# Expert loop with rounded weights in a ring of nine half chunks and a lead of four chunks

### Which function is being tuned?

```python
D_MODEL, D_EXPERT, N_EXPERTS, MOE_BLOCK = 1024, 1536, 16, 128

def expert_block(args):
    xb, e = args
    return (jax.nn.silu(xb @ w_g[e]) * (xb @ w_u[e])) @ w_d[e]

y_blk = lax.map(expert_block, (x_blk, block_e)).reshape(-1, d)
y = y_blk[dest].reshape(n_tok, TOP_K, d) * weight[..., None]
```

### Which lines change?

The high ring becomes one tile of nine half chunks (it held three whole chunks), and four chunks instead of three are prepared ahead of the loop and ahead of each block. A half waits for the use of the half nine places before it, instead of six. The low part of a chunk whose halves lie at the two ends of the ring is formed by two instructions. To make room, the output row shares the input row's page (the next input row is loaded after the last output row is stored), the product with up is written over the SiLU of the gate, and the output gain moves to another page and is loaded later. The raw ring stays at six chunks.

```diff
-HIGH_E = 3
+HIGH_E = 9
+LEAD_E = 4
-        ehigh = [parts_page(f"expert_high_{r}", 2 * r, CH * P) for r in range(HIGH_E)]
+        ehigh = parts_page("expert_high", 0, HIGH_E * KF)
-        xrow = page(8, D)
+        xrow = page(19, D)
         hs = page(11, 2, 512)
         yrow = page(19, D)
-        hh = page(41, 2, 512)
+        hh = hs
-        gate_moe = page(6, D)
+        gate_moe = page(41, D)
+        def high_part(half, n=1):
+            at = half % HIGH_E * KF
+            return ehigh[:, at:at + n * KF]
 # SyncE
-            sp.dma_start(gate_moe, scratch["gd"].partition_broadcast(P)).then_inc(S["gains_in"], 16)
             n_blocks = load_plan(sp)
             sp.wait_ge(S["rows_stored"], 16 * 2 * NTX)
+            sp.dma_start(gate_moe, scratch["gd"].partition_broadcast(P)).then_inc(S["gains_in"], 16)
...
                     if c == 8:
                         sp.wait_ge(S["turned_split"], i * 5 + 2)
+                        sp.wait_ge(S["y_stored"], i * 16 + 16)
 # ScalarE
-                nc.scalar.activation(ehigh[c % HIGH_E][:, at], ring_e[c % RING_E][:, at], ACT.Copy) \
+                nc.scalar.activation(high_part(2 * c + half), ring_e[c % RING_E][:, at], ACT.Copy) \
                     .then_inc(weights_high_e, 1)
-                            expert_high(c % CHUNKS_E, half, i * 2 * CHUNKS_E + (2 * c + half + 8),
+                            expert_high(c % CHUNKS_E, half, i * 2 * CHUNKS_E + (2 * c + half + (14 - HIGH_E)),
...
-                    act.wait_ge(S["h_made"], i * 3 + (n + 2 if n else 3))
...
-                high(3, 4)
+                high(4, 5)
                 gate(0)
-                high(5, 6, 7, 8)
+                high(6, 7, 8, 9)
                 gate(1)
-                high(9, 10)
+                high(10, 11)
                 turned_high(0)
-                high(11, 12)
+                high(12, 13)
                 gate(2)
-                high(13, 14)
+                high(14, 15)
                 turned_high(1)
...
-                high(15, 16)
+                high(16, 17)
                 turned_high(2)
-                high(17, 18, 19, 20)
+                high(18, 19, 20, 21)
 # VectorE
+                low, raw = elow[c % RING_E], ring_e[c % RING_E]
+                if 2 * c % HIGH_E == HIGH_E - 1:
+                    nc.vector.tensor_tensor(low[:, 0:KF], raw[:, 0:KF], high_part(2 * c).bitcast(F32), ALU.subtract)
+                    nc.vector.tensor_tensor(low[:, KF:], raw[:, KF:], high_part(2 * c + 1).bitcast(F32), ALU.subtract) \
+                        .then_inc(weights_split_e, 1)
+                else:
+                    nc.vector.tensor_tensor(low[:], raw, high_part(2 * c, 2).bitcast(F32), ALU.subtract) \
+                        .then_inc(weights_split_e, 1)
...
-                low(3, 4, 5, 6)
+                low(4, 5, 6, 7)
                 made(0)
-                low(7, 8, 9, 10)
+                low(8, 9, 10, 11)
                 made(1)
-                low(11)
+                low(12)
                 h_low(0)
-                low(12, 13, 14)
+                low(13, 14, 15)
                 made(2)
                 h_low(1)
...
-                low(15, 16)
+                low(16, 17)
                 h_low(2)
-                low(17, 18, 19, 20)
+                low(18, 19, 20, 21)
                 dve.wait_ge(S["y_stored"], i * 16 + 16)
```

More of the change, by code:

```diff
@@ L1372, in up_half @@
                         at = slice((kt % 4) * 512, (kt % 4 + 1) * 512)
-                        ins = three(ps[:], xhigh[:, kt, :], xlow[:, kt, :], ehigh[c % HIGH_E][:, at],
+                        within = slice((kt % 2) * 512, (kt % 2 + 1) * 512)
+                        ins = three(ps[:], xhigh[:, kt, :], xlow[:, kt, :], high_part(2 * c + kt % 4 // 2)[:, within],
                                     elow[c % RING_E][:, at], kt == 0, kt == KT - 1, kt % 2 == 0)
@@ L1402, in _ @@
                         at = slice((kt % 2) * D + n * 512, (kt % 2) * D + (n + 1) * 512)
-                        ins = three(down[n][:], hhigh[:, kt, :], hlow[:, kt, :], ehigh[c % HIGH_E][:, at],
+                        within = slice(n * 512, (n + 1) * 512)
+                        ins = three(down[n][:], hhigh[:, kt, :], hlow[:, kt, :], high_part(2 * c + kt % 2)[:, within],
                                     elow[c % RING_E][:, at], kt == 0, kt == FET - 1, n == 0)
@@ L1832, in expert_high @@
                 at = slice(half * D, (half + 1) * D)
-                nc.scalar.activation(ehigh[c % HIGH_E][:, at], ring_e[c % RING_E][:, at], ACT.Copy) \
+                nc.scalar.activation(high_part(2 * c + half), ring_e[c % RING_E][:, at], ACT.Copy) \
                     .then_inc(weights_high_e, 1)
-            for c in range(HIGH_E):
+            for c in range(LEAD_E):
                 for half in range(2):
@@ L1889, in _ @@
                         .then_inc(S["turned_high"], 1)
-                high(15, 16)
+                high(16, 17)
                 turned_high(2)
-                high(17, 18, 19, 20)
+                high(18, 19, 20, 21)
             act.wait_ge(S["y_stored"], n_blocks * 16 + 16)
-            for r in range(HIGH_E, RING_E):
+            for r in range(LEAD_E, RING_E):
                 act.wait_ge(weights_in_e[r], n_blocks * (16 * CHUNKS_E // RING_E) + 16)
@@ L2453, in expert_low @@
                 dve.wait_ge(weights_high_e, made)
-                nc.vector.tensor_tensor(elow[c % RING_E][:], ring_e[c % RING_E],
-                                        ehigh[c % HIGH_E][:].bitcast(F32), ALU.subtract).then_inc(weights_split_e, 1)
-            for c in range(HIGH_E):
+                low, raw = elow[c % RING_E], ring_e[c % RING_E]
[6 more added lines that the diff above has]
+                        .then_inc(weights_split_e, 1)
+            for c in range(LEAD_E):
                 expert_low(c, 2 * c + 2)
@@ L2534, in _ @@
             dve.sem_inc(S["h_made"], 3)
-            dve.wait_ge(S["gains_in"], 16)
             def turned_low(dst, high_part, ps, count, bank):
@@ L2547, in _ @@
                 turned_low(xlow[:, q, :], xhigh[:, q, :], psum[n], n + 1, n)
+            dve.wait_ge(S["gains_in"], 16)
             with dve.Fori(0, n_blocks) as i:
@@ L2586, in _ @@
                     dve.sem_inc(bank_free_e[bank_e[f"d{n}"][0]], 1)
-            dve.wait_ge(weights_split_e, n_blocks * CHUNKS_E + HIGH_E)
+            dve.wait_ge(weights_split_e, n_blocks * CHUNKS_E + LEAD_E)
             dve.sem_inc(S["moe_dve_done"], 1)
```

### Where does the old version spend its time?

One profiled execution on the slowest core, in us unless ns is written; L12 is line 12 of the kernel. 1 busy time (PEld: TensorE's weight loads), 2 busy tenths in 40 slices (PEclk: granted clock), 3 DMA queues, 4 the chain that ended last, 5 costly groups with the idle time before them and its releaser, 6 DMA issues.

```text
span 3034.6 us, 35824 instructions
## 1 busy us (share of the span) xinstructions
PE 2843.0 (94%) x12878; PEld 2225.2 (73%) x12878; DVE 1834.3 (60%) x1942; ACT 1423.0 (47%) x1857; POOL 344.2 (11%) x317
## 2 busy tenths in 40 slices
PE   7999999995999999999997689999999989899999
PEld 1547888874777777777776568888877767788887
DVE  3435664454798989989898764544332784354432
ACT  2323323323777777777875543333223457433321
POOL 1200100042100101001016300000012221000000
PEclk9999999996999999999999799999999999899999
DMA  6920732323799998999998452222221110022221
GB/s 237 334 83 28 272 144 84 127 70 146 298 380 360 362 370 350 381 358 362 373 353 343 37 93 84 98 97 97 97 92 70 57 55 29 29 97 97 97 97 70
DMA packets 92833, 546.93 MB, mean 180 GB/s; under 512 B 9472, under 2 KB 21136, under 8 KB 34416
## 3 DMA queue, kind: packets, MB, share of 16 engines
q1 hardware_dynamic: 82016, 486.70, 43.3%
q0 software_dynamic: 10416, 58.53, 5.5%
q10 hardware_dynamic: 288, 0.15, 0.0%
HBM read 516.51 MB, written 41.42 MB: 184 GB/s over the span
## 4 chain that ended last, share of the span: by engine, by line
PE 76%; DVE 11%; issue 6%; ACT 4%; DMA 1%; DVEq 0%; POOL 0%; SPq 0%; ACTq 0%; POOLq 0%; PEldq 0%
PE bank L408 41%; PE bank L346 6%; PE bank L1359 6%; PE bank L1363 5%; PE bank L1362 5%; DVE expert_low L2454 3%; ACT expert_high L1833 1%; PE bank L1343 1%; PE bank L1624 1%; DVE arena L2583 1%; DVE expert_x_low L2539 1%; PE bank L1551 1%; PE bank L1632 1%; DVE parts_a L835 1%; PE bank L1613 1%
## 5 line engine op out<-in xcount | busy, mean ns | idle before, releaser
L2454 DVE TENSOR_TENSOR expert_low<-arena,expert_high 128x2048 fp32r<-128x2048 f32 x291 | 690.7, 2404 | 87.9 <-ACT expert_high L1833 70.3
L1833 ACT ACTIVATE expert_high<-arena 128x1024 fp32r<-128x1024 f32 x582 | 599.5, 1059 | 202.5 <-PE bank L1359 126.8
L835 DVE TENSOR_TENSOR weight_parts<-ring_pages,weight_parts 128x1024 fp32r<-128x1024 f32 x185 | 227.2, 1229 | 463.6 <-ACT weight_parts L827 462.5
L827 ACT ACTIVATE weight_parts<-ring_pages 128x1024 fp32r<-128x1024 f32 x185 | 195.9, 1060 | 410.8 <-PE bank L408 398.2
L408 PE MATMUL bank<-high_b,weight_parts 128*128 128x512 f32 x1168 | 373.0, 401 | 8.5 <-DVE weight_parts L835 6.3
L1359 PE MATMUL bank<-expert_high,expert_x_low 128*128 128x512 f32 x768 | 305.6, 398 | 21.9 <-DVE expert_low L2454 20.3
L1363 PE MATMUL bank<-expert_low,expert_x_high 128*128 128x512 f32 x768 | 300.5, 391 | 0.0
L1362 PE MATMUL bank<-expert_high,expert_x_high 128*128 128x512 f32 x768 | 300.1, 391 | 0.0
L408 PEld LDWEIGHTS bank<-high_b,weight_parts 128*128 128x128 f32 x1168 | 220.5, 191 | 68.7 <-issue 20.7
L408 PE MATMUL bank<-low_b,weight_parts 128*128 128x512 f32 x584 | 230.1, 394 | 0.0
L408 PE MATMUL bank<-high_g,weight_parts 128*128 128x512 f32 x608 | 217.2, 392 | 2.2 <-DVE low_g L2706 2.2
(11 more groups left out here) (505 smaller groups left out, 4563.5 us busy)
## 6 DMA issues: line engine op xcount, KB each, us to landing
arena<-in_we_stream SPq DMA_DIRECT2D x294, 1024.0 KB, 6.7
ring_pages<-in_wb_stream SPq DMA_DIRECT2D x93, 1024.0 KB, 4.8
ring_pages<-in_wa_stream SPq DMA_DIRECT2D x49, 1024.0 KB, 4.8
arena<-in_mod POOLq DMA_DIRECT2D x16, 1024.0 KB
xbuf<-arena POOLq DMA_DIRECT2D x25, 512.0 KB, 15.9
arena<-xbuf SPq DMA_DIRECT2D x17, 512.0 KB, 7.3
ybuf<-arena SPq DMA_DIRECT2D x16, 512.0 KB, 2.6
arena<-kd SPq DMA_DIRECT2D x16, 256.0 KB, 13.0
```

The source lines that it names most:

```text
L827: nc.scalar.activation(high, src, ACT.Copy).then_inc(weights_high, 1)
L835: nc.vector.tensor_tensor(low, src, high.bitcast(F32), ALU.subtract).then_inc(weights_split, 1)
L1833: nc.scalar.activation(ehigh[c % HIGH_E][:, at], ring_e[c % RING_E][:, at], ACT.Copy) \
L2454: nc.vector.tensor_tensor(elow[c % RING_E][:], ring_e[c % RING_E], ehigh[c % HIGH_E][:].bitcast(F32), ALU.subtract).then_inc(weights_split ...
```

### How fast was the old version?

| what | before |
|---|---|
| median of three runs | 3039.64 us |
| span of the profiled execution | 3034.6 us |
| TensorE products, busy | 2843.0 us (94%) |
| VectorE busy | 1834.3 us (60%) |
| ScalarE busy | 1423.0 us (47%) |
| loads of expert weights | x294, 1024.0 KB each |
| inside the loop, 1060 to 1120 us: TensorE, VectorE, ScalarE busy | 57.73, 54.29, 47.36 of 60 us |
| same stretch: granted TensorE clock, DMA share, rate | 1.00, 0.94, 370 GB/s |

### Did it help?

Slower: a run takes 0.87% more time than it did.

The changed kernel took 3065.92 us (3062.04 to 3069.92) against 3040.18 us for the kernel before beside it: a ratio of 1.0087, 95% interval [1.0072, 1.0102]. It is slower by 26 us; 3014 us, and faster, had been forecast.

A forecast was written before the change was run, and what follows sets the result against it. TensorE was taken as the pace, 49.7 us of products in a 54.63 us block, some 3 us waits. Gaining 1.6 us at each of sixteen block starts, 26 us, gave 3014 us, range 2992 to 3036.

The forecast's parts named there:

- The larger high ring: Expert loop: with nine half chunks the rounding of chunk 3 no longer waits for the new block; 1.6 us per block gained.
- the 26 us that were forecast: Whole expert loop: sixteen blocks, each gaining 1.6 us at its start.
- In the middle I expect little: Around the down product: second hidden part about 1 us late behind chunk 15's low part, replacing the present wait for chunk 15.
- The block's start: First four chunks take TensorE 13.1 us for 11.0 us of work; chunk 4 ready near 1268.3, needed 1268.1; 1.6 us gained.
- The raw ring: Weight loads: still six chunks; a load starts when TensorE leaves the chunk six earlier and lands 6.7 us later.
- The way to the other side: Chunk 15 and those ahead land later than 6.7 us, hidden part 2 to 3 us late every block; about 3055 us; slower 0.13.

### Why was the prediction wrong?

The main cause of the slower time is the order of VectorE's list. With that list alone put back to a lead of three chunks, and the ring of nine half chunks, the shared page, ScalarE's lead of four and everything else kept, the kernel took 3014.99 us, against 3065.92 us for the changed kernel and some 3038 us for the kernel before: 51 us hang on which low parts VectorE forms ahead of its work on rows.

- **The larger high ring: it pays, but not where the prediction put the gain.** The prediction said that roundings wait for TensorE to leave a place in the ring, and that this costs TensorE time at the block's start, of which it took 1.6 us as gained. The waits of the roundings were read rightly: with the larger ring kept and both engines' lists put back, ScalarE's waits for TensorE between 830 and 1620 us fell from 109.0 to 18.5 us, and the kernel took 3016.54 us, 21 us less than before. But TensorE's waits at the start, for chunks 3 and 4, fell only from 19.3 to 15.8 us in that stretch, and those for chunk 15 in the middle of the block, 12.2 us, went altogether. So it is partly luck that these 21 us lie near the 26 us that were forecast. They belong to the ring with the pages moved for it, which were not tried apart, and not to the lead.
- **"In the middle I expect little": the step that failed.** The prediction moved one low part ahead of the second hidden part, took 1 us of lateness for it, and set that against the wait for chunk 15 that went away. It left out that the low part of chunk 17 moves ahead of the third hidden part too, and that the last product with up moves behind chunk 15, so that the third turn waits as well. Measured in one block: 0.79 us before the turn, 0.33 us for the second hidden part and 1.41 us for the third, 2.53 us together, against 0.87 us for chunk 15 before. Between 830 and 1620 us it is 34.9 us of waits against 12.2 us. A restart makes it dearer: the first product after a wait takes 0.50 us in the chain of waits where the others step by 0.23. With only the row product put ahead again, so that these three waits were left, the kernel took 3039.15 us, 24 us more than with all of VectorE's list back.
- **The block's start: right up to chunk 4, and SyncE was left out.** The prediction saw the fourth chunk's low part ahead of the row product and counted until chunk 4 was ready. In a later block of the changed kernel TensorE reaches chunk 4 after 11.04 us (1221.88 to 1232.92) and before the change after 12.73 us (1256.98 to 1269.71; the 1270.20 that the prediction took is the second product of that chunk), a gain of 1.7 us. But the prediction did not follow the row product to SyncE, which stores the rows before it issues the next load, that of chunk 6, and there TensorE waits 0.71 us. Nor does the gain stay when the hidden rows no longer hold TensorE back: with only the down half of VectorE's list put back, so that the row product was still late, TensorE waited 1.35 us for chunk 4, 0.63 us for chunk 6 and 0.62 us for chunk 15, and the kernel took 3050.57 us, 36 us more than with all of the list back. With the list back and the load of chunk 6 issued 2.4 us later, it took 3047.28 us, 32 us more, so the late load would be enough for nearly all of that loss.
- **The raw ring: named, its weight not seen.** The prediction said that the raw ring still has six chunks and that a load lands 6.7 us after its issue. It used this only to time the fourth chunk. In the run with the load held, 2.4 us of delay cost 2.3 us of period in one block (55.24 against 52.98 us) and 2.15 us in the mean, so the loads have almost no room in this loop, and time that TensorE or SyncE lose there comes back through them.
- **The way to the other side: near in size, another cause.** It named hidden parts that come 2 to 3 us late in every block, as loads land late, and 3055 us. The waits for hidden rows add up to 2.53 us. But the trace shows VectorE busy with low parts in front of them, and they stay as long (0.78, 0.33 and 1.41 us) in the run with the row product put ahead, where the next loads start earlier (5.1 against 8.1 us after the block's first product). So they come from the order, and not from a load that lands just then. The chance given to it, 0.13, was too low: the list was in the diff, and the third hidden part could have been followed in it.

What stays open: whether a lead of four would pay with a seventh raw chunk. That was not tried. How the 51 us of the complete change divide between hidden rows and held loads is only bounded by the partial runs (24 us with the hidden rows misplaced, 36 us with the row product late), which add up to more than 51. In the profiled executions the loop begins some 5 us later than before. A wait for the first input rows that is 2.2 us longer takes part of it in every run with the new pages, where the load of the output gain stands ahead of these rows in SyncE's queue; that this load is the reason was not tested.

### What carries over to other kernels?

A deeper buffer and a longer lead are two changes: the buffer takes waits away, while the lead says which work is done first on an in-order engine, and work that another engine waits for now must not stand behind work for later. When an item moves in one engine's list, follow each thing it passes to the engine that waits for it, the queue that issues loads included. Where the loads have no room left, as here, lateness of the engine that lets them go comes back in each turn of the loop: 2.15 us of 2.4 in the run with the load held.

### What did the runs show of the hardware?

VectorE's subtraction of half a chunk has two durations in the same block. VectorE's timeline of the changed kernel, then GpSimd's instructions beside the first two:

```profile
1228.28 2.22 DVE L2464 TENSOR_TENSOR expert_low<-arena,expert_high 128x1024 fp32r<-128x1024 f32 x1 [0.63 <-DVE arena L2597]
1230.42 2.45 DVE L2465 TENSOR_TENSOR expert_low<-arena,expert_high 128x1024 fp32r<-128x1024 f32 x1
...
1256.98 1.23 DVE L2464 TENSOR_TENSOR expert_low<-arena,expert_high 128x1024 fp32r<-128x1024 f32 x1 [0.22 <-DVE expert_h_low L2552]
1258.13 1.22 DVE L2465 TENSOR_TENSOR expert_low<-arena,expert_high 128x1024 fp32r<-128x1024 f32 x1
```

```profile
1228.19 1.22 POOL L1067 TENSOR_TENSOR arena<-arena 128x576 f32<-128x576 f32 x1
1229.49 2.29 POOL L1068 TENSOR_TENSOR arena<-arena 128x576 f32<-128x576 f32 x1
```

The same shape takes 1.23 us while GpSimd is idle and 2.22 to 2.45 us while it works. The Trainium skill (GPSIMD Engine Reference, Specifications) says that GpSimd shares its access to SBUF with VectorE and contends with VectorE instructions that have two SBUF inputs; the trace agrees, as this subtraction has two. GpSimd's work is let go by VectorE's row product, so in the changed kernel it falls on chunk 4, which stands right behind it. This is not what made the kernel slower: in the kernel before it falls on the low parts behind the row product too, and four whole chunks take 11.12 us there (from 1262.93 us), where three take 6.70 us without GpSimd (from 1251.48 us): some 2.2 us more in a block, as in the changed kernel.
